# A PEER block on one core: index decoding in 16 bits, joined one-hots, and a second block of sums inside the building of a weight matrix

**Profiler page.** One profiled execution on the slowest core, in us unless ns is written; L12 is line 12 of the kernel. 1 busy time (PEld: TensorE's weight loads), 2 busy tenths in 40 slices (PEclk: granted clock), 3 DMA queues, 4 the chain that ended last, 5 costly groups with the idle time before them and its releaser, 6 DMA issues.

```text
span 2112.5 us, 15179 instructions
## 1 busy us (share of the span) xinstructions
PE 1399.8 (66%) x4982; PEld 815.7 (39%) x4982; DVE 1546.1 (73%) x1909; ACT 379.2 (18%) x843; POOL 761.9 (36%) x582
## 2 busy tenths in 40 slices
PE   2899999989999998950000034400038999999990
PEld 1444554589897444420000033300035444444440
DVE  5745678776562227599999999999988665666668
ACT  2000021422121010000000199900054000000000
POOL 0001110000000004246586867758832444444442
PEclk8999998999997999975555555555579999999995
DMA  9999993033213828988899989889955999999995
GB/s 397 421 395 396 380 401 130 12 119 120 78 43 159 357 100 335 421 362 329 352 419 374 417 352 421 367 363 421 422 216 197 412 413 414 413 413 413 414 413 227
DMA packets 122018, 676.53 MB, mean 320 GB/s; under 512 B 13568, under 2 KB 13888, under 8 KB 65248
## 3 DMA queue, kind: packets, MB, share of 16 engines
q0 software_dynamic: 82944, 469.80, 54.9%
q1 hardware_dynamic: 38912, 205.84, 24.3%
q10 hardware_dynamic: 96, 0.03, 0.0%
HBM read 673.49 MB, written 2.13 MB: 320 GB/s over the span
## 4 chain that ended last, share of the span: by engine, by line
DMA 30%; DVE 22%; PE 22%; issue 13%; POOL 11%; ACT 1%; DVEq 1%; SPq 0%; POOLq 0%; ACTq 0%
DMA PT<-in_v_hi,RING 14%; POOL RING L335 10%; DMA RING<-in_peer_u,RING 7%; DVE RING L1348 6%; PE PS L609 5%; DVE PS L1351 4%; PE PS L349 4%; DMA ACC<-in_v_hi,RING 3%; DMA RING<-in_ada_q 3%; DMA RING<-in_ada_w 2%; PE PS L390 2%; PE PS L599 2%; PE PS L592 2%; PE PS L570 1%; DVE ACC L1298 1%
## 5 line engine op out<-in xcount | busy, mean ns | idle before, releaser
L335 POOL DMA_INDIRECT RING<-in_peer_u,RING x256 | 476.4, 1861 | 444.9 <-DVEq L1331 203.6
L1348 DVE SCALAR_TENSOR_TENSOR RING<-RING,H 128x2048 f32<-128x2048 f32 x256 | 571.4, 2287 | 43.9 <-DMA RING<-in_peer_u,RING 40.0
L753 PE MATMUL PS<-H,RING 128*128 128x512 f32 x1024 | 442.9, 595 | 3.9 <-DMA H<-in_v_lo 3.2
L1351 DVE SCALAR_TENSOR_TENSOR PS<-PT,RING,PS 128x1024 f32<-128x1024 f32 x192 | 247.4, 1289 | 123.9 <-DMA PT<-in_v_hi,RING 116.3
L349 PE MATMUL PS<-RING 128*128 128x512 f32 (+1 forms) x704 | 301.9, 589 | 0.4 <-ACT MODT L812 0.4
L753 PEld LDWEIGHTS PS<-H,RING 128*128 128x128 f32 x1024 | 195.5, 191 | 250.6 <-issue 245.7
L335 POOL DMA_INDIRECT PT<-in_v_hi,RING x192 | 186.5, 971 | 248.6 <-DVE PS L1351 241.3
L736 PE MATMUL PS<-MAT,PT 128*128 128x128 f32 x2 | 0.9, 474 | 406.7 <-DVE RING L1359 406.7
L349 PEld LDWEIGHTS PS<-RING 128*128 128x128 f32 x704 | 136.0, 195 | 158.3 <-issue 154.0
L745 PE MATMUL PS<-ACC 128*128 128x128 f32 x512 | 105.4, 371 | 130.3 <-ACT ACC L982 102.4
L736 PEld LDWEIGHTS PS<-MAT,PT 128*128 128x128 f32 x2 | 0.4, 182 | 407.2 <-DVE RING L1359 407.2
(11 more groups left out here) (270 smaller groups left out, 1674.6 us busy)
## 6 DMA issues: line engine op xcount, KB each, us to landing
RING<-in_weights_in SPq DMA_DIRECT2D x79, 1024.0 KB, 10.9
RING<-in_ada_w POOLq DMA_DIRECT2D x64, 1024.0 KB, 8.4
H<-in_v_lo SPq DMA_DIRECT2D x128, 512.0 KB, 6.7
RING<-in_ada_q SPq DMA_DIRECT2D x32, 1024.0 KB, 17.4
XW<-in_x SPq DMA_DIRECT2D x2, 2048.0 KB, 8.8
RING<-mod_rows SPq DMA_DIRECT2D x4, 1024.0 KB, 10.8
RING<-in_peer_u,RING POOLq DMA_INDIRECT x256, 12.4
PT<-in_v_hi,RING POOLq DMA_INDIRECT x192, 14.1
```

The lines of the kernel that those rows point to most:

```text
L335: pool.indirect_dma_start(gslot[j % NW], None, table, bass.IndirectOffsetOnAxis(ap=eidx[:, t, j:j + 1], axis=0),).then_inc(g_slot[j % NW], 16)
L753: last = mm(PS[:, 2 * t + i, :], WT[t][:, i1, :], vstream[i1 % 4][:, i * 512:(i + 1) * 512], start=(i1 == 0), stop=(i1 == NK - 1))
L1348: v.scalar_tensor_tensor(uslot[s], uslot[s], 1.0, h3[:, t, :], ALU.mult, ALU.mult, accum_out=dots[:, t, ds(i * NW + s, 1)]).then_inc(S["us ...
L1351: v.scalar_tensor_tensor(vsum[t][1], vslot[s], dots[:, t, ds(i * NW + s, 1)], vsum[t][1], ALU.mult, ALU.add).then_inc(S["used"], 1)
```

**Timings so far.**

| | us |
|---|---|
| median of 3 runs (2115.54 to 2126.05) | 2123.17 |
| the profiled execution | 2114.34 |
| its span | 2112.5 |
| TensorE busy | 1399.8 |
| VectorE busy | 1546.1 |
| GpSimd busy | 761.9 |
| ScalarE busy | 379.2 |

**Reference program.**

```python
scores = jnp.einsum("bshpd,hpnd->bshpn", q, sub_keys)
s_top, i_top = lax.top_k(scores, 16)
cand = s_top[..., 0, :, None] + s_top[..., 1, None, :]
cand_idx = i_top[..., 0, :, None] * 128 + i_top[..., 1, None, :]
s_fin, pos = lax.top_k(cand.reshape(..., 256), 16)
e_idx = jnp.take_along_axis(cand_idx.reshape(..., 256), pos, axis=-1)
gate = jax.nn.softmax(s_fin, axis=-1)
...
act = jax.nn.gelu(jnp.einsum("tkd,td->tk", expert_u[ei], hx), approximate=False) * gi
out = jnp.einsum("tk,tkd->td", act, expert_v[ei])
```

**Patch.** In a selection the indices, the positions and the one-hots that look the indices up become 16-bit integers instead of float32. In the second weight matrix VectorE's two plain one-hots of a group are made by one comparison with broadcast operands instead of two with a scalar. And two blocks of eight sums of pass 2 stand inside the building of that matrix, after 11 and 22 groups, where one stood, after 16.

```diff
+        IOTA16 = sb("IOTA16", [P, TOPK], u16)
...
-        topf = ACC[:, 1536:1600]
+        topf = ACC[:, 1536:1568].bitcast(u16)
+        hot = [ACC[:, 512:768].bitcast(u16), ACC[:, 0:256].bitcast(u16)]
...
-        posf = ACC[:, 1088:1152].rearrange("p (w s) -> p w s", w=2)
+        posf = ACC[:, 1088:1120].bitcast(u16).rearrange("p (w s) -> p w s", w=2)
...
-            iota = col("iota", 0, TOPK).unsqueeze(1).broadcast_to([P, GS, TOPK])
+            own(v.tensor_copy(IOTA16[:, :], col("iota", 0, TOPK)))
+            iota = IOTA16[:, :].unsqueeze(1).broadcast_to([P, GS, TOPK])
...
                 for w in range(2):
-                    own.post(v.tensor_tensor(onehot[w].rearrange("p (s b) -> p s b", b=TOPK), iota, bc(posf[:, w, :], TOPK),
+                    own.post(v.tensor_tensor(hot[w].rearrange("p (s b) -> p s b", b=TOPK), iota, bc(posf[:, w, :], TOPK),
                                              ALU.is_equal))
                 own.wait()
                 for w in range(2):
-                    oh = onehot[w].rearrange("p (h a b) -> p h a b", h=2, a=TOPK)
+                    oh = hot[w].rearrange("p (h a b) -> p h a b", h=2, a=TOPK)
                     own.post(v.tensor_tensor(oh, oh, tf[:, :, w, :].unsqueeze(2).broadcast_to([P, 2, TOPK, TOPK]), ALU.mult))
                 own.wait()
                 for w in range(2):
-                    own.post(v.tensor_reduce(isel[:, t, w, g * GS:(g + 1) * GS], onehot[w].rearrange("p (s b) -> p s b", b=TOPK), AX.X, ALU.add))
+                    own.post(v.tensor_reduce(isel[:, t, w, g * GS:(g + 1) * GS], hot[w].rearrange("p (s b) -> p s b", b=TOPK), AX.X, ALU.add))
...
-                    for k in range(2, 4):
-                        own.post(v.tensor_scalar(rl[:, 0, k, :], col("iota"), idx2T[:, k0 + k:k0 + k + 1], None,
-                                                 ALU.is_equal))
+                    own.post(v.tensor_tensor(rl[:, 0, 2:4, :], col("iota").unsqueeze(1).broadcast_to([P, 2, P]),
+                                             bc(idx2T[:, k0 + 2:k0 + 4], P), ALU.is_equal))
...
-            one_hots(0, 16)
+            one_hots(0, 11)
             experts(2, 0, 1)
-            one_hots(16, 32)
-            experts(2, 1, 16)
+            one_hots(11, 22)
+            experts(2, 1, 2)
+            one_hots(22, 32)
+            experts(2, 2, 16)
```

More of the change, by code:

```diff
@@ L52, in build @@
           cols, mats, masks, vg, vb, og, lng, lnb, n2g, fg, out):
-    f32, u32, u8 = mybir.dt.float32, mybir.dt.uint32, mybir.dt.uint8
+    f32, u32, u16, u8 = mybir.dt.float32, mybir.dt.uint32, mybir.dt.uint16, mybir.dt.uint8
     ALU, ACT, AX = mybir.AluOpType, mybir.ActivationFunctionType, mybir.AxisListType
```

**After the run.** Change in run time: -0.37%.

| | before | after |
|---|---|---|
| median of 20 runs, us | 2118.99 | 2112.33 |
| lowest and highest, us | 2108.58 to 2128.64 | 2098.02 to 2118.14 |
| ratio to before, 95% interval | | 0.9963, 0.9946 to 0.998 |
| span of the profiled execution, us | 2112.5 | 2107.9 |

By the medians the change makes the kernel 6.7 us faster, 0.31%; the ratio in the table, which is not formed from the two medians, says 0.37%, with an interval of 0.20 to 0.54% (4.2 to 11.4 us). The gain is less than the 20 us by which single executions of either kernel differ, so the medians carry the total and the traces carry its parts.

A forecast was written before the change was run, and what follows sets the result against it. The prediction took VectorE to set the pace while the experts' inputs are gathered. From 2123 us it took 5 for the products, 1 for the joined one-hot and 0 for the second block: 2117 us, range 2107 to 2127.

The forecast's parts named there:

- That a selection's time counts in full: While experts' inputs are gathered, VectorE sets the pace, so what a selection loses should leave the total time, eight times over.
- That only the products get faster: In each selection, only the two 16-bit products speed up, not the comparisons; all four halving would give 11 us, the ceiling.
- The size of that term: The gain from the two products in the selections: 0.6 us a selection, 5 us in all.
- The joined one-hot: In the second weight matrix, one comparison for two one-hots saves up to 0.2 us in each of 32 groups; counted 1 us.
- That the second block of sums comes to nothing: Second block in the building: a TensorE hole of 11 to 12 us, paid back at the end; net zero.
- The way to slower, that the end gives back only half: Hole paid in full, TensorE restarts at lower clock, last sums wait for transfers: 2125 to 2130 us; slower by over 0.5%: 0.10.

**Why the prediction was right, and where a term was off.**

It said 2117 us from a start of 2123, so 6 us faster; measured were 2112.33 against 2118.99, 6.7 us faster. The main cause is that each of the eight selections is 0.54 us shorter, because its two 16-bit products take 421 instead of 688 ns: 4.3 us in all. The second cause is the joined one-hot, 2.0 us over 32 groups. Together that is 6.3 us, within the interval of 4.2 to 11.4 us of the measured gain. The second block of sums inside the building of the weight matrix is worth nothing that these runs can tell from zero. That 6 us came so close to 6.7 is in part luck: one term was 0.7 us too high and another 1 us too low. The forecast of 2117 us lies 4.7 us above the measured time mostly because it started from a median of three runs, 2123.17 us, and that of twenty is 2118.99.

- **That a selection's time counts in full: right.** VectorE had been seen busy in 20.00 of 20 us after a selection. With the comparisons made three times, 2.66 us more in each selection, the kernel took 21.1 us more against 21.3 by the rows, and the waits for gathers stayed at 39.9 us.
- **That only the products get faster: right.** The step was that the comparison repeats one element of an operand. Products went to 421 ns and comparisons stayed at 688. A comparison added without the repetition took 425 ns and a product added with it 692 ns. The Trainium skill, VectorE: DVE Perf Modes, What auto-detection actually checks, asks for every tensor to be 16-bit with a step of one either way before an operation takes two elements at a time; the trace agrees, with 421 and 425 ns in unit steps against 688 and 692 with a repeated element. The Trainium skill, VectorE: DVE Perf Modes, The perf-mode tier table, gives a reduction the plain rate in bf16 as in fp32; the trace agrees, as the sums over the one-hots took 681 ns in float32 and in 16-bit integers.
- **The size of that term: a little high.** It was put at 0.6 us a selection and 5 us in all, and is 0.54 and 4.3. With the selections put back to float32 the median was 3.5 us higher than the changed kernel's, at 2115.79 us.
- **The joined one-hot: right way, half the size.** What VectorE saves in each group of the second weight matrix, by making its two plain one-hots with one comparison, was put at 1 us in all, because ScalarE was busy in 4.90 of 5 us, which was read as ScalarE holding the pace. That step failed. With the two separate one-hots put back, a group came every 1.67 us instead of 1.60 and the building took 77.0 us instead of 74.9, so VectorE's row held the pace: 4 one-hots, the joined one and 0.15 us until its own semaphore comes round. A busy share near one did not mean that ScalarE could go no faster: its instructions overlap, 1.68 us of them in the 1.51 us from one group to the next while it catches up (groups start at 1550.64, 1552.15 and 1553.66 us). The saving of up to 0.2 us a group was wrong as well: the two one-hots overlap, so joining them saves 0.06 to 0.07 us and not the 0.14 by their lengths. All of it, and not the small part that the forecast kept, reached the length of the building.
- **That the second block of sums comes to nothing: right.** The hole, in which TensorE stands still while VectorE makes the eight sums, was put at 11 to 12 us and is 11.3 with the restart; the first is 10.9. With no, one and two blocks of eight sums inside the building of the second weight matrix, that building and all that follows it take together 565.4, 564.2 and 564.8 us, and the medians are 2112.69, 2114.14 and 2112.33 us. A sum is owed either way, and where the sums at the end stand back to back, each one made earlier shortens the end by about its own length: beside the dense product 219 or 220 sums are made in all three kernels, and the run at the end holds 37, 28 and 21.
- **The way to slower, that the end gives back only half:** it did not come. The clock did fall to 0.50 in each hole and TensorE restarted there, but that lies inside the 10.9 and 11.3 us. The run of sums that wait for no gather, at the end, was 28 long and is 21 now, so there was enough of it to shorten.

**What to carry to other kernels.**

In these runs a 16-bit type paid on VectorE's two-source operations only where every operand was walked in unit steps: look at the innermost step of each operand, and expect nothing from the operation that broadcasts along it (a repetition in an outer dimension did no harm, 421 and 425 ns). An engine whose busy share is near one need not be the one that sets the pace: see how fast its groups follow where nothing holds it back. Work that another engine's idle transfers could cover is worth moving only if the end waits for those transfers; here the end waits for VectorE's own sums, so moving eight of them pays back the time of about eight, and no more. To tell whether a time is free or paid, multiply the operation and see whether all of it arrives; a dose of 21 us is read in a few runs where 4 us drowns.

**What the runs showed of the hardware that was not expected.**

- A sum inside the building starts 1.32 us after the one before, and at the end 1.43 us after it (1.83 us from one block of eight to the next), with the same 1.29 us of work. In the changed kernel a block of eight takes 10.6 us in a hole (1561.46 to its end at 1572.02), and 11.3 us at the end (2065.75 to 2077.08), with 0.5 us more until the next block. The rows of the queue:

```profile
L1354 DVEq FUSED_REGOPS  x240: 57/57/75, 1618.0 to 2087.5; - x120
```

  With two, one and no blocks in the building these are 240, 248 and 256, so a block written as a loop of one turn has none, and each sum in the long loops has one of 57 ns ahead of it. At the end the register operation starts at 2067.08 us, when the sum before it is over, and the next sum at 2067.18, which is about the difference. No run takes it away, so that it is the cause is not shown.
- The time at which the first product starts ranges from 810.6 to 824.9 us over the eight traces, though ahead of it nothing but one selection differs (by up to 2.7 us) and the one cast that makes its 16-bit row of numbers. So a good part of the 20 us between executions of one kernel can arise before the part that the change touches.
